# Seven products instead of eight for gate and up tiles in the second layer's FFN

**Trace summary.** One profiled execution on the slowest core, in us unless ns is written; L12 is line 12 of the kernel. 1 busy time (PEld: TensorE's weight loads), 2 busy tenths in 40 slices (PEclk: granted clock), 3 DMA queues, 4 the chain that ended last, 5 costly groups with the idle time before them and its releaser, 6 DMA issues.

```text
span 1676.4 us, 29767 instructions
## 1 busy us (share of the span) xinstructions
PE 1593.4 (95%) x11978; PEld 1455.8 (87%) x11978; DVE 726.2 (43%) x1477; ACT 532.7 (32%) x995; POOL 652.6 (39%) x284
## 2 busy tenths in 40 slices
PE   5898889899999999999989999998999999999997
PEld 3657855698999999999878888886989999999997
DVE  2558856416666245661454444445166610111113
ACT  1433255424222112222443343344242221122224
POOL 2213841152565435564222222223525533333451
PEclk9899999899999999999989999998999999999998
DMA  8675410024545335542243333331244432222321
GB/s 281 208 262 175 113 40 2 1 75 139 162 151 168 108 115 180 168 141 73 54 121 92 99 96 91 103 92 40 84 143 150 126 106 79 66 88 75 93 83 57
DMA packets 240953, 188.59 MB, mean 112 GB/s; under 512 B 12504, under 2 KB 228224, under 8 KB 233584
## 3 DMA queue, kind: packets, MB, share of 16 engines
q1 hardware_dynamic: 228720, 181.49, 35.5%
q10 hardware_dynamic: 12160, 6.09, 1.2%
HBM read 175.44 MB, written 8.50 MB: 110 GB/s over the span
## 4 chain that ended last, share of the span: by engine, by line
PE 85%; issue 5%; ACT 4%; DVE 3%; POOL 1%; DMA 1%; SPq 0%; POOLq 0%; ACTq 0%; DVEq 0%
PE lin L605 66%; PE lin L622 4%; PE O L688 2%; PE S L865 2%; PE O L914 1%; PE O L983 1%; PE T L894 1%; PE S L757 1%; ACT act_hi L1237 1%; PE S L936 1%; PE S L800 1%; PE T L951 1%; PE lin L958 1%; POOL w_lo L1616 1%; PE lin L970 1%
## 5 line engine op out<-in xcount | busy, mean ns | idle before, releaser
L1616 POOL TENSOR_TENSOR w_lo<-w_raw,w_hi 128x1024 fp32r<-128x1024 f32 (+2 forms) x186 | 537.8, 2892 | 758.1 <-ACT w_hi L1188 758.1
L605 PE MATMUL lin<-act_hi,w_hi 128*128 128x288 f32 (+1 forms) x2304 | 343.7, 302 | 12.1 <-ACT act_hi L1216 5.8
L605 PE MATMUL lin<-act_hi,w_lo 128*128 128x288 f32 (+1 forms) x2304 | 343.5, 299 | 4.5 <-POOL w_lo L1616 4.5
L605 PEld LDWEIGHTS lin<-act_hi,w_hi 128*128 128x128 f32 (+1 forms) x2304 | 321.0, 192 | 23.8 <-issue 16.9
L605 PE MATMUL lin<-act_lo,w_hi 128*128 128x288 f32 (+1 forms) x2304 | 336.8, 297 | 0.0
L605 PEld LDWEIGHTS lin<-act_hi,w_lo 128*128 128x128 f32 (+1 forms) x2304 | 319.6, 190 | 11.7 <-issue 6.3
L605 PEld LDWEIGHTS lin<-act_lo,w_hi 128*128 128x128 f32 (+1 forms) x2304 | 317.8, 189 | 3.8 <-issue 3.5
L1188 ACT ACTIVATE w_hi<-w_raw 128x1024 fp32r<-128x1024 f32 (+2 forms) x186 | 204.6, 1101 | 174.0 <-PE lin L605 161.0
L2106 DVE SCALAR_TENSOR_TENSOR acc<-ada_raw,cs_w,acc 128x2048 f32<-128x2048 f32 x56 | 192.3, 3475 | 0.0
L2088 DVE TENSOR_TENSOR hf<-sg,lin 128x576 f32<-128x576 f32 x44 | 33.2, 754 | 266.6 <-PE lin L605 263.0
L2040 DVE SCALAR_TENSOR_TENSOR x<-lin,mods,x 128x512 f32<-128x512 f32 (+1 forms) x80 | 37.7, 513 | 254.5 <-PE lin L605 254.5
(11 more groups left out here) (267 smaller groups left out, 1592.0 us busy)
## 6 DMA issues: line engine op xcount, KB each, us to landing
w_raw<-in_w_ffn_in SPq DMA_DIRECT2D x88, 512.0 KB, 3.8
ada_raw<-in_w_ada SPq DMA_DIRECT2D x36, 1024.0 KB, 6.3
w_raw<-in_w_ffn_out SPq DMA_DIRECT2D x32, 704.0 KB, 4.6
w_raw<-in_w_in_b SPq DMA_DIRECT2D x32, 512.0 KB, 4.3
w_raw<-in_w_in_a SPq DMA_DIRECT2D x16, 512.0 KB, 5.8
ada_qo<-in_w_ada SPq DMA_DIRECT2D x8, 1024.0 KB, 7.1
ada_raw<-in_w_ada_final SPq DMA_DIRECT2D x8, 1024.0 KB, 6.0
bk<-cum_dram SPq DMA_DIRECT2D x16, 416.0 KB, 6.3
```

The costliest lines, as they stand in the source:

```text
L605: last = nc.tensor.matmul(lin_u(u)[0:m, tok], w, (lo if p == 2 else hi)[:, t, tok], start=(p == 0 and t == 0), stop=(p == 2 and t == kt - 1))
L1616: TT(w_lo[:, u % 2, 0:n], w_raw[:, u % 2, 0:n], w_hi[:, u % 2, 0:n].bitcast(F32), ALU.subtract)\
```

**Starting point.**

| What | us |
|---|---|
| median of 3 runs (1678.9 to 1681.22) | 1681.2 |
| the profiled execution's own time | 1678.2 |
| its span | 1676.4 |
| busy in the span: TensorE matmul | 1593.4 (95%) |
| busy: VectorE | 726.2 (43%) |
| busy: GpSimd | 652.6 (39%) |
| busy: ScalarE | 532.7 (32%) |

**Task.**

```python
def ada_modulate(h, shift, scale):
    return h * (1.0 + scale[:, None, :]) + shift[:, None, :]

def swiglu(h, w_in, w_out):
    gate, up = split_cols(h @ w_in, (D_FF, D_FF))
    return (jax.nn.silu(gate) * up) @ w_out
...
        sh1, sc1, gt1, sh2, sc2, gt2 = jnp.split(cs @ w_ada[i] + b_ada[i], 6, axis=-1)
...
        h = ada_modulate(rms_norm(x, g_ffn[i]), sh2, sc2)
        x = x + gt2[:, None, :] * swiglu(h, w_ffn_in[i], w_ffn_out[i])
    shf, scf = jnp.split(cs @ w_ada_final + b_ada_final, 2, axis=-1)
    y = ada_modulate(rms_norm(x, g_final), shf, scf)
```

**Modification.** In layer 2's FFN the first two tiles stay as they were. Each of the other 20 (9 in the first half, 11 in the second) is computed as a 2x2 block product. Rows of blocks are gate and up, the inner dimension is cut into channel tiles 0 to 3 and 4 to 7, and columns are the two token halves. In Strassen's manner (Winograd's form) seven block products replace eight, each of 3 passes x 4 channel tiles = 12 matmuls of 288 columns. Four sums of weight blocks (S1 to S4, VectorE, 512 columns) are made for each pair, four sums of token blocks (T1 to T4) once, and seven additions of 288 columns (VectorE) put the results together. The pair's weights are loaded as one 1 MB block into the buffer that the modulation sums used, and the split blocks go into a ring of five slots. The eight modulation sums of layer 2's FFN move to layer 1's FFN, whose halves now have 16 sums each, and their collection and transposes move ahead with them.

The diff, cut to its core; `i` names the product, `n` the pair:

```diff
 U_F1 = U_OB + KT
+FULL = 2
+U_F1B = U_F1 + 2 * FULL + KT
+U_END = U_F1B + KT
+
+
+N_A, N_B = HT - FULL, HT
+N_ALL = N_A + N_B
+W_S1, W_A11, W_S2, W_S3, W_A12, W_S4, W_A22 = range(7)
+Q4 = 512
+
+
+def step(n, which):
+
+    return 7 * n + which
 
...
+            def pair_load(n):
+
+                if n < 2:
+                    sp.wait_ge(ada_acc, 2 * 4 * KT)
+                else:
+                    sp.wait_ge(ws_lo_p, pool_lo(n - 2, W_A22))
+                tile = n + FULL
+                for g in range(2):
+                    sp.dma_start(ada_raw[:, n % 2, g * KT * P:(g + 1) * KT * P].rearrange("p (t n) -> p t n", t=KT),
+                                 wi[:, g * DFF + tile * P:g * DFF + (tile + 1) * P]
+                                 .rearrange("(t p) n -> p t n", p=P)).then_inc(pair_in[n % 2], 16)
...
+            def product(n, i):
+
+                q = 7 * n + i
+                first = n in (0, N_A)
+                u_last = U_F1 + 2 * FULL - 1 if n == 0 else U_F1B - 1
+                pe.wait_ge(ws_hi, q + 1)
+                if i == W_S1:
+                    if first:
+                        pe.wait_ge(lin_free[(u_last - 1) % 2], free_count(u_last - 1))
+                    if n >= 1:
+                        pe.wait_ge(sv_step, step(n - 1, S_C22))
+                if i == W_A11:
+                    if first:
+                        pe.wait_ge(lin_free[u_last % 2], free_count(u_last))
+                    if n >= 1:
+                        pe.wait_ge(sv_step, step(n - 1, S_C11))
+                if i == W_S2 and n >= 1:
+                    pe.wait_ge(sv_step, step(n - 1, S_C12))
+                if i == W_S3 and n >= 1:
+                    pe.wait_ge(sv_step, step(n - 1, S_C21))
+                if i == W_A12:
+                    pe.wait_ge(x1_done, n + 1)
+                if i == W_S4:
+                    pe.wait_ge(sv_step, step(n, S_U1))
+                if i == W_A22:
+                    pe.wait_ge(sv_step, step(n, S_U2))
+                if n == 0 and i in (W_S1, W_S2, W_S3, W_A22):
+                    pe.wait_ge(th_done, {W_S1: 1, W_S3: 2, W_S2: 3, W_A22: 4}[i])
+                bank = {W_S1: B3, W_A11: B1, W_S2: B2, W_S3: B4, W_A12: B1, W_S4: B2, W_A22: B4}[i]
+                for p in range(3):
+                    if p == 1:
+                        if i in (W_S1, W_S4):
+                            pe.wait_ge(ws_lo_v, vec_lo(n, i))
+                        else:
+                            pe.wait_ge(ws_lo_p, pool_lo(n, i))
+                    if p == 2 and n == 0:
+                        if i in (W_S1, W_S2):
+                            pe.wait_ge(tl_p, 1 if i == W_S1 else 2)
+                        if i in (W_S3, W_A22):
+                            pe.wait_ge(tl_v, 1 if i == W_S3 else 2)
+                    act, tt = ((act_hi, T_hi), (act_lo, T_lo))[p // 2]
+                    for t in range(4):
+                        mov = {W_S1: tt[:, 0, t, :], W_A11: act[:, t, 0:HALF], W_S2: tt[:, 1, t, :],
+                               W_S3: tt[:, 2, t, :], W_A12: act[:, 4 + t, 0:HALF], W_S4: act[:, 4 + t, HALF:TOK],
+                               W_A22: act[:, t, HALF:TOK]}[i]
+                        last = nc.tensor.matmul(bank, ring(w_lo if p == 1 else w_hi, q)[:, t * P:(t + 1) * P], mov,
+                                                start=(p == 0 and t == 0), stop=(p == 2 and t == 3))
+                last.then_inc(sp_done, 1)
+
             out_linear(U_OA, KT, ((ohi_done, 0), (olo_done, 0)), act_hi, act_lo, nz=1)
-            ffn_half(U_F0, 1, ACT_N1, 0, lambda: ada_collect(3), after_first)
-            ffn_half(U_F0 + FFN_N, None, None, HT, lambda: ada_collect(4), after_second, 2)
+            ffn_half(U_F0, 1, ACT_N1, 0, None, lambda: ada_collect(3), after_first)
+            ffn_half(U_F0 + FFN_N, None, None, HT, begin_second, lambda: ada_collect(5), after_second,
+                     lambda: ada_collect(6), 2)
...
                 b_body(it, False)
             b_body(PAIRS // 2 - 1, True)
 
-            out_linear(U_OB, KT, split_ready(ACT_OB), act_hi, act_lo, [(p, KT - 1) for p in range(3)], nz=3)
-            ffn_half(U_F1, 3, ACT_N3, 2 * HT, lambda: ada_collect(6), after_third)
-            ffn_half(U_F1 + FFN_N, None, None, 3 * HT, nz_out=4)
+            out_linear(U_OB, KT, split_ready(ACT_OB), act_hi, act_lo, [(p, KT - 1) for p in range(3)],
+                       after_out_b, nz=3)
+            first_units(U_F1, P, 3, ACT_N3)
+            for u in range(U_F1 + 2, U_F1 + 2 * FULL):
+                linear(u)
+            for n in range(N_A):
+                for i in range(7):
+                    product(n, i)
+            out_linear(U_F1 + 2 * FULL, HT, ((hid_ready, 2 * HT),) * 2, hid_hi, hid_lo, pairs=N_A)
+            for n in range(N_A, N_ALL):
+                for i in range(7):
+                    product(n, i)
+            out_linear(U_F1B, HT, ((hid_ready, 3 * HT),) * 2, hid_hi, hid_lo, nz=4, pairs=N_ALL)
...
+            def hi_part(n, i):
+
+                q = 7 * n + i
+                before = last_use(q)
+                if before is not None:
+                    act.wait_ge(sp_done, before + 1)
+                else:
+                    act.wait_ge(mm_done, (U_F1 + 2 * FULL if n == 0 else U_F1B) - (SLOTS[q] < 2))
+                if i in (W_A11, W_A12, W_A22):
+                    if i == W_A11:
+                        act.wait_ge(pair_in[n % 2], 32 * (n // 2 + 1))
+                    A(ring(w_hi, q), raw_block(n, i), ACT.Copy).then_inc(ws_hi, 1)
+                else:
+                    act.wait_ge(s_sum, 4 * n + {W_S1: 1, W_S2: 2, W_S3: 3, W_S4: 4}[i])
+                    A(ring(w_hi, q), sum_block(i), ACT.Copy).then_inc(ws_hi, 1)
...
+            def x1_copy(n):
+
+                act.wait_ge(sp_done, 7 * n + W_A11 + 1)
+                A(x1[:, :], B1, ACT.Copy).then_inc(x1_done, 1)
+            def hid_hi_pair(n):
+
+                act.wait_ge(hf_done, n + 1)
+                A(hid_hi[:, (n + FULL) % HT, :], hf[:, :], ACT.Copy).then_inc(hidhi_done, 1)
...
+            def pair_stage(n0, n1, u_out):
+
+                for n in range(n0, n1):
+                    if n > n0:
+                        silu_c12(n - 1)
+                    hi_part(n, W_A12)
+                    hi_part(n, W_S4)
+                    x1_copy(n)
+                    if n == 0:
+                        t_hi(3)
+                    hi_part(n, W_A22)
+                    if n > n0:
+                        hid_hi_pair(n - 1)
+                    if n + 1 < n1:
+                        hi_part(n + 1, W_S1)
+                        hi_part(n + 1, W_A11)
+                    if n + 1 < n1:
+                        hi_part(n + 1, W_S2)
+                    silu_c11(n)
+                    if n + 1 < n1:
+                        hi_part(n + 1, W_S3)
+                    else:
+                        act.wait_ge(sp_done, 7 * n + W_A12 + 1)
+                        split_hi(u_out, HT * P)
+                silu_c12(n1 - 1)
+                hid_hi_pair(n1 - 1)
...
+            def lo_part(n, i):
+
+                q = 7 * n + i
+                pool.wait_ge(ws_hi, q + 1)
+                raw = raw_block(n, i) if i in (W_A11, W_A12, W_A22) else sum_block(i)
+                TT(ring(w_lo, q), raw, ring(w_hi, q).bitcast(F32), ALU.subtract).then_inc(ws_lo_p, 1)
...
+            def pair_stage(n0, n1, u_out):
+
+                for i in (W_A11, W_S2, W_S3):
+                    lo_part(n0, i)
+                for n in range(n0, n1):
+                    lo_part(n, W_A12)
+                    lo_part(n, W_A22)
+                    if n + 1 < n1:
+                        for i in (W_A11, W_S2, W_S3):
+                            lo_part(n + 1, i)
+                split_lo(u_out, HT * P)
+
+            for u in range(U_F1 + 1, U_F1 + 2 * FULL):
+                split_lo(u, N)
+            for j in range(2):
+                t_lo(j)
+            pair_stage(0, N_A, U_F1 + 2 * FULL)
+            out_stage(U_F1 + 2 * FULL, HT * P, 0)
+            pair_stage(N_A, N_ALL, U_F1B)
+            out_stage(U_F1B, HT * P, 0, 4)
 
...
                 for t in range(HT):
                     ffn_tile(u0, half * HT, t, NB if half == 0 and t == 0 else HALF)
-                    ada_sums(half * (HT + 2) + t)
+                    if half == 1 and t == 0:
+                        ada_mods(4, T_ADA[4])
+                    ada_sums(half * (HT + 5) + t)
                 for m in range(KT - 2 * half):
                     residual_tile(u0 + 2 * HT, 40, m)
-                    if half == 0 and m in (2, 5):
-                        ada_sums(HT + m // 5)
-                    if half == 0 and m == 0:
-                        ada_mods(3, T_ADA[3])
-                    if half == 1 and m < 2:
-                        ada_mods(4 + m, T_ADA[4 + m])
+                    if m == 0:
+                        ada_mods(5 if half else 3, T_ADA[5 if half else 3])
+                    if 1 <= m + half <= 5:
```

(222 more changed lines are left out.)

130 lines of the change are left out of this document (113 added, 17 removed).

**Effect.** Run time stayed within half a per cent, down by 0.29%.

The change makes the kernel faster by 0.3%: 1674.85 us (median of 6 runs, 1673.93 to 1677.94) beside 1680.35 us before (6 runs, 1678.9 to 1681.39). The ratio is 0.9971, with a 95% interval of 0.9958 to 0.9984. Of the 31.9 us that 240 fewer matmuls are worth, about 5.5 us arrived.

The account below looks back on a forecast made before the run. The prediction took TensorE to set the time in layer 2's FFN. From 1681.2 us it took 31.9 us for dropped matmuls and added 5 us (3 us stall, 2 us waits), giving 1654 us, range 1647 to 1667.

Parts of the forecast that it names:

- 240 matmuls of 0.133 us go, 31.9 us on the path: Layer 2's FFN: 20 of 22 tile pairs drop from 96 to 84 matmuls, saving 31.9 us, all on the path.
- TensorE gains or loses nothing by the moved modulation sums: Sums, transposes and collection leaving layer 2's FFN return in layer 1, so TensorE's change from them is zero.
- The added work fits beside the 11.2 us that TensorE needs for a pair: Per 11.2 us pair in layer 2's FFN: VectorE 8.2 to 9.6 us, GpSimd 8.3, ScalarE about 6; all fit.
- 3 us of stall at the first pair: At layer 2's first pair, GpSimd must first split the new token blocks; estimated stall 3 us.
- 2 us for extra waits of 140 products: In layer 2's FFN pairs, the extra waits of 140 block products add an estimated 2 us.
- The way to the other side: VectorE's chain with handoffs exceeds 12.8 us a pair; at 13.5 us, 14 us more, about 1695 us; slower 0.08.

**Why the prediction was wrong.**

The direction was right, and the gain was not: 1654 us was forecast (1647 to 1667), 1674.85 us came, 5.5 us below the kernel before in place of 27 us.

- *240 matmuls of 0.133 us go, 31.9 us on the path.* Right. With GpSimd's subtractions at the start, in the pairs and ahead of the output units of layer 2's FFN cut to a few columns or made memsets, and nothing else changed, the kernel took 1648.04 us beside 1680.83 us before (ratio 0.9803, 0.9785 to 0.982), and a pair's 84 matmuls took 11.1 us.
- *TensorE gains or loses nothing by the moved modulation sums.* Nearly right: from the third unit of layer 1's FFN to the end of layer 2's mixer it is 3.5 us more than before (803.42 us in place of 799.95 us), of which 2.3 us are the moved collection and transposes themselves; 1.2 us are lost.
- *The added work fits beside the 11.2 us that TensorE needs for a pair: 8.2 to 9.6 us on VectorE, 8.3 us on GpSimd.* This step failed. VectorE's price was taken from operations that read a matmul bank (754 ns per 576 columns) or stood beside little of GpSimd's work (883 ns). Undisturbed, the sum is right: six operations of 512 columns, seven of 288 and two of 576 are 6 x 0.685 + 7 x 0.448 + 2 x 0.757 = 8.8 us. But 8 of the 15 operations read both inputs from SBUF, and GpSimd subtracts blocks in SBUF for more than half of the pair stage (65.89 of 107.50 us). In the changed kernel such an operation of 512 columns took up to 1780 ns and the gate multiply 1757 ns, VectorE was busy for 95% of the pair stage, and a pair took up to 12.07 us. The two engines' times were each fitted under 11.2 us, as if they ran independently. Undisturbed, the 8 operations are 5.6 us (6 x 0.685 + 2 x 0.757) and GpSimd's five subtractions 6.5 us (1.29 us each); one after the other that is 12.1 us, more than 11.2 us.
- *3 us of stall at the first pair.* Too small: about 11 us beside the trace of the kernel with GpSimd's subtractions cut (from the third unit's start to the end of the first half's pairs 131.3 - 115.0 = 16.3 us, less 5.3 us of slower pairs: from 1272.6 us on, 728 matmuls took 101.6 us, at 0.132 us 96.3). Half of it is TensorE at a lower clock after its gaps: 48 matmuls took 9.2 us and 24 took 5.9 us, against 6.4 and 3.2.
- *2 us for extra waits of 140 products.* None was seen: with GpSimd's low parts cut to 8 columns, the 924 matmuls of the second half's pairs ran in one piece of 122.26 us.
- *The hand overs from the pairs to the output units* had no term in the sum; they cost 2.4 us each (5.27 us against 2.88 us with GpSimd's subtractions cut).
- *The way to the other side*, VectorE's chain at 13.5 us a pair, named the right engine and chain, at too high a price and without the reason.

The trace of the kernel before agrees with the failed step's reason (timeline: start, us, engine, operation, count, idle time before it):

```profile
1271.11 6.75 DVE L2106 SCALAR_TENSOR_TENSOR acc<-ada_raw,cs_w,acc 128x2048 f32<-128x2048 f32 x2
1271.43 4.28 POOL L1616 TENSOR_TENSOR w_lo<-w_raw,w_hi 128x1024 fp32r<-128x1024 f32 x1 [4.12 <-ACT w_hi L1188]
...
1484.53 2.40 POOL L1616 TENSOR_TENSOR w_lo<-w_raw,w_hi 128x1024 fp32r<-128x1024 f32 x1 [4.86 <-ACT w_hi L1188]
```

GpSimd's split of 1024 columns took 4.28 us beside two of VectorE's modulation sums, which read two blocks from SBUF, and 2.40 us in the FFN's second half, where there are no such sums. The 3339 ns from which the prediction had GpSimd's price were a mean over the stage with these sums.

**The main cause: VectorE's operations with two SBUF inputs stand still while GpSimd's subtractions read SBUF, and so VectorE paces the pairs, the hand overs to the output units and part of the start.** When GpSimd's low parts were made by memsets, which read nothing, and every wait and VectorE operation stayed, VectorE's 512-column operations fell from as much as 1780 ns to 685 to 693 ns and the time to 1661.36 us, a ratio to the kernel before of 0.9894 in place of 0.9971. With GpSimd's other subtractions at the start and ahead of the output units cut as well, the ratio went from 0.9894 to 0.9803, and nearly all of the forecast gain was there. In this second step GpSimd's own time went together with its reads, and some 5.5 us of the start's loss are TensorE's lower clock, whose fall the runs do not explain; so the share of the hold at the start is not shown by itself. From the traces of that kernel (1648.04 us) and of the changed kernel, the loss divides so: 5.3 and 5.5 us in the pairs of the two halves, about 11 us at the start, and 2.4 us at each hand over (5.27 against 2.88 us), 26.6 us together, beside 25.9 us between the two spans (1672.2 and 1646.3; this FFN began 0.7 us later in the second).

**What to carry to other kernels.**

When VectorE and GpSimd both work in a stage, do not fit their busy times under the limit one by one: count VectorE's operations with two SBUF inputs and GpSimd's operations that read SBUF as one queue, and take VectorE's durations from rows with the same kind of operands. Saving matmuls by sums on VectorE pays only as far as that joint queue has room; a sum that reads one operand from a matmul bank stays out of it. A single long GpSimd operation at a hand over can hold back a short VectorE operation for its whole length.

**What the hardware showed that I had not expected.**

- One operation can be held for the whole length of another: a 576-column multiply of VectorE that takes 757 ns alone stood for 3.15 us and ended 0.6 us after GpSimd's 3.21 us split. Additions with one bank operand were 441 ns beside reading GpSimd operations and 448 ns without them. GpSimd waits too: its subtractions of 512 columns from the loaded weights took 1675 ns on the mean beside VectorE's operations, 1.28 us at the least.
- TensorE's granted clock fell in the changed kernel after its gap of 3.1 us: 0.57 from 1253 to 1260 us, where matmuls ran partly at the lower of its two levels, 1.2 GHz, and 0.50 from 1266.70 to 1272.60 us after the next gap of 3.7 us. But with GpSimd's low parts made by memsets, a gap of 3.08 us at the place of the first was followed by a granted clock of 1.00 (16 matmuls in 2.40 us), and the next gap, 3.50 us, by 0.72 (1265.46 to 1271.50 us). What makes the difference is left open.
